# Decoder step with attention: token tiles stationary in the value projection, values stationary in attention, outputs kept transposed

## The edit

Values are projected in four chunks of 256 channels (two weight chunks): for each of 8 tiles of 128 tokens the tile is stationary and 256 weight columns stream, 24 matmuls for a tile. The result has tokens on partitions; ScalarE writes it out with the token's inverse root as its scale, which VectorE has turned before ("turn_roots"). The transposes of the values are gone. The sample's 8 new values are projected apart from the raw weights ("vnew"), in place of the last 8 columns of an item. In attention 64 value channels are stationary and the 128 turned weights stream, the two heads going to the two halves of the output partitions; the output keeps channels on partitions. The dilated softmax's division moves from the output to the weights ("share_out"), the norms of the outputs are sums by a matrix of ones, and the turning of the results is gone. The weight buffers become three slots in which the lo part overwrites the raw weights, with loads, splits and subtractions at listed steps. The dense stage has 11 buffers, of which the first is filled at the start of the last value chunk. Below, the core of the diff.

```diff
@@ -53,7 +53,13 @@
 
 OUT, UP = D_MODEL // 256, D_FF // 256
 PIECES = OUT + 2 * UP
-SLOTS = 10
+SLOTS = 11
+
+TILES = SEQ // P
+VSLOTS = 12
...
-PROMPT_AT = [(9, 20, 18), (17, 32, 30), (28, 44, 42), (40, 50, 48), (54, 68, 66), (64, 80, 78), (75, 92, 90), (86, 95, 94)]
+PROMPT_AT = [(9, 24), (18, 28), (30, 48), (40, 52), (54, 72), (64, 76), (78, 96), (86, 96)]
+
+WEIGHTS = [("k", 0, 0), ("k", 1, 1), ("v", 1, 2), ("v", 0, 0), ("k", 2, 1), ("k", 3, 0), ("v", 3, 2), ("v", 2, 1)]
...
-        kv = [(c, k, j) for k in (SB, DIL) for c, j in (
-            ("k", 0), ("k", 1), ("v", 0), ("k", 2), ("v", 1), ("k", 3), ("v", 2), ("v", 3))]
+        kv = [(c, k, j) for k in (SB, DIL) for c, j in (("k", 0), ("k", 1), ("v", 0), ("k", 2), ("k", 3), ("v", 1))]
         self.chunks = q + kv
         self.first_item = {}
         n = 0
         for c, (what, k, j) in enumerate(self.chunks):
             self.first_item[c] = n
-            n += 1 if what == "q" else 3
+            n += {"q": 1, "k": 3, "v": TILES}[what]
...
-                final = pp == 2 * PAIRS - 1
-                for r in range(1 if final else 3):
-                    put(v_in + r, "vturn", pp, r)
-                for h in range(2):
-                    for part in range(1 if final else 2):
-                        put(value, "value", pp, h, part)
+                if value < 96:
+                    put(value, "value", pp)
+        for k in (SB, DIL):
+            for g in range(2):
+                put(48 * k + (8, 32)[g], "vnew", k, g)
...
-        for step in (("vturn", last, 2), ("so_new", DIL), ("vturn", last, 1), ("result", SB), ("so_add", DIL), ("own", DIL),
-                     ("result_out", SB), ("ahead",), ("value", last, 0, 1), ("natural", DIL), ("value", last, 1, 1),
-                     ("out", 0), ("norm", DIL, 1), ("norm", DIL, 0), ("out", 1)):
+        put(93, "dv", 2)
+        put(94, "so_new", DIL)
+        put(95, "so_add", DIL)
+        put(95, "own", DIL)
+        put(93, "squares", SB)
+        put(94, "norm", SB)
+
+        for step in (("ahead",), ("out", 0, 0), ("out", 0, 1), ("natural", DIL), ("value", 2 * PAIRS - 2), ("value", 2 * PAIRS - 1),
+                     ("squares", DIL), ("out", 1, 0), ("norm", DIL), ("out", 1, 1)):
...
+            for s in range(VSLOTS):
+                self.steps.append(("vslot", c, s))
+                for tile in range(TILES):
+                    if (3 * KC * (tile + 1) - 1) // (2 * KC) == s:
+                        self.steps.append(("item", c, tile))
+                self.steps += after[m]
+                m += 1
...
+    raw_loads_at, splits_at, lows_at = {}, {}, {}
+    for k in (SB, DIL):
+        k0, k1, v0, k2, k3, v1 = (plan.chunk_of[x] for x in (
+            ("k", k, 0), ("k", k, 1), ("v", k, 0), ("k", k, 2), ("k", k, 3), ("v", k, 1)))
+        n = 8 * k
+        raw_loads_at["chunk", k0] = [n + 1, n + 2]
+        raw_loads_at["chunk", k1] = [n + 3]
+        raw_loads_at["chunk", v0] = [n + 4]
+        raw_loads_at["chunk", k2] = [n + 5, n + 6]
+        raw_loads_at["chunk", k3] = [n + 7]
+        splits_at["item", k0, 1] = [n + 1]
+        splits_at["item", k0, 2] = [n + 2]
+        splits_at["item", k1, 0] = [n + 3]
+        splits_at["item", v0, 2] = [n + 4]
+        splits_at["item", k2, 0] = [n + 5]
+        splits_at["item", k2, 1] = [n + 6]
+        splits_at["item", k3, 0] = [n + 7]
+        if k == SB:
+            raw_loads_at["chunk", v1] = [8]
+            splits_at["item", v1, 2] = [8]
+        lows_at["item", k0, 1] = [n + 1]
+        lows_at["vnew", k, 0] = [n + 2, n + 3]
+        lows_at["item", v0, 2] = [n + 4]
+        lows_at["item", k2, 0] = [n + 5]
+        lows_at["vnew", k, 1] = [n + 6, n + 7]
+    lows_at["item", plan.chunk_of["v", SB, 1], 2] = [8]
...
+                    if s in raw_loads_at:
+                        sp.wait_ge(acc_done, plan.first_item[c])
+                        for n in raw_loads_at[s]:
+                            load_weights(n)
...
+                if s == ("chunk", plan.chunk_of["v", DIL, 1]):
+                    sp.wait_ge(acc_done, plan.first_item[s[1]])
+                    sp.dma_start(d["w"][:, 0, :], a["w_rest"][0]).then_inc(cx.piece_loaded[0], 16)
                 if s[0] == "ahead":
 
                     sp.wait_ge(acc_done, plan.items)
-                    for n in range(SLOTS):
+                    for n in range(1, SLOTS):
...
-            def low(c):
-                pool.wait_ge(hi_done, c - KEYS_AT + 1)
-                pool.tensor_tensor(out=t["w_lo"][:, c % 2, :], in0=t["w_raw"][:, c % 2, :],
-                                   in1=t["w_hi"][:, c % 2, :].bitcast(F32), op=ALU.subtract).then_inc(low_by_pool, 1)
+            def low(n):
+                what, k, j, slot = loads_of[n]
+                pool.wait_ge(hi_done, n + 1)
+                if what == "v":
+                    wait_made(pool, ("vnew", k, j // 2))
+                pool.tensor_tensor(out=w_parts[:, slot, 0, :], in0=w_raw[:, slot, 0, :], in1=w_parts[:, slot, 1, :].bitcast(F32),
+                                   op=ALU.subtract).then_inc(low_by_pool, 1)
...
+            def value_slot(c, s):
+
+                what, k, g = chunks[c]
+                if s == 0:
+                    wait_low(pe, c)
+                one, two = load_slot["v", k, 2 * g], load_slot["v", k, 2 * g + 1]
+                w_lo, w_hi = (w_parts[:, one:two + 1:two - one, x, :].rearrange("p s (k n) -> p s k n", k=KC) for x in range(2))
+                for n in range(2 * KC * s, 2 * KC * (s + 1)):
+                    tile, kc, part = n // (3 * KC), n % (3 * KC) // 3, n % 3
+                    i = plan.first_item[c] + tile
+                    if kc == 0 and part == 0:
+                        wait_out(pe, i - 2)
+                    x, w = ((x_hi, w_hi), (x_lo, w_hi), (x_hi, w_lo))[part]
+                    last = pe.matmul(acc[:, i % 2, 0:2 * P], x[:, kc, tile * P:(tile + 1) * P], w[:, :, kc, :],
+                                     start=(kc == 0 and part == 0), stop=(kc == KC - 1 and part == 2))
+                    if kc == KC - 1 and part == 2:
+                        last.then_inc(acc_done, 1)
+
+            def new_values(k, g):
+
+                m_ps = free_bank(("vnew", k, g))
+                pe.wait_ge(sample_normed, 1)
+                for j in range(2):
+                    what = ("v", k, 2 * g + j)
+                    pe.wait_ge(w_loaded[load_slot[what]], 16 * slot_loads[load_number[what]])
+                for kc in range(KC):
+                    for n in range(4):
+                        w = w_raw[:, load_slot["v", k, 2 * g + n // 2], 0, :].rearrange("p (k n) -> p k n", k=KC)
+                        last = pe.matmul(m_ps[n * 32:n * 32 + TS, 0:HD], u["x_new"][:, kc, :], w[:, kc, n % 2 * HD:(n % 2 + 1) * HD],
+                                         start=(kc == 0), stop=(kc == KC - 1))
+                last.then_inc(misc_done, 1)
...
-            def value(pp, h, part):
+            def value(pp):
 
                 k, j = pair(pp)
-                pe.wait_ge(copied, 4 * pp + 2 * h + part + 1)
-                wait_copied(pe, ("vturn", pp, part))
-
-                pe.wait_ge(o_copied, 2 * pp)
-                if pp == 2 * PAIRS - 1:
-
-                    pe.wait_ge(logits, 2 * PAIRS)
-                for c in range(part * 4, part * 4 + 4):
-                    last = pe.matmul(value_sums(pp, h), u["wT"][:, h, c, :],
-                                     u["V"][:, pp % 2, c, h * HD:(h + 1) * HD], start=(c == 0), stop=(c == QT - 1))
-                if part:
-                    last.then_inc(o_done, 1)
+                pe.wait_ge(copied, 4 * pp + 4)
+                wait_out(pe, plan.last_item("v", k, j // 2))
+                if pp:
+                    pe.wait_ge(o_copied, pp)
+                out = value_sums(pp)
+                for c in range(QT):
+                    for h in range(2):
+                        last = pe.matmul(out[h * HD:(h + 1) * HD, :], u["V"][:, c, j % 2 * P + h * HD:j % 2 * P + (h + 1) * HD],
+                                         u["wT"][:, pp % 2, h, c, :], start=(c == 0), stop=(c == QT - 1))
+                last.then_inc(o_done, 1)
...
-            def v_turn(pp, r):
-                k, j = pair(pp)
-
-                pe.wait_ge(acc_out, plan.last_item("v", k, j) + (r > 0))
-                m_ps = free_bank(("vturn", pp, r))
-                if r < 2:
-                    for b in range(4):
-                        x = (r * 4 + b) * P
-                        last = pe.transpose(m_ps[:, b * P:(b + 1) * P], u["VT"][:, x:x + P], t["ident"])
-                else:
-                    last = pe.transpose(m_ps[0:TS, 0:P], u["VT"][:, SEQ:T], t["ident"])
-                last.then_inc(small["vturn", pp, r][1], 1)
...
             def natural(k):
 
                 m_ps = free_bank(("natural", k))
                 pe.wait_ge(owned, k + 1)
-                for c in range(PAIRS):
```

(138 more changed lines are left out.)

303 lines of the change are left out of this document (135 added, 168 removed).

## The program it belongs to

```python
def _qkv(x, g, w):
    b, t = x.shape[:2]
    proj = _rmsnorm(x, g) @ w
...
def _sb_attend(q, k, v, mask, sb_bias):
    z = jnp.einsum('bqhd,bkhd->bhqk', q.astype(jnp.float32), k.astype(jnp.float32)) * (q.shape[-1] ** -0.5)
    z = z + sb_bias.astype(jnp.float32)[None, :, None, None]
    log_1m = jnp.where(mask, jax.nn.log_sigmoid(-z), 0.0)
    excl = lax.cumsum(log_1m, axis=3, reverse=True) - log_1m
    a = jnp.where(mask, jnp.exp(jax.nn.log_sigmoid(z) + excl), 0.0)
    return jnp.einsum('bhqk,bkhd->bqhd', a, v.astype(jnp.float32)).astype(q.dtype)
...
def _dilated_prompt(q, k, v, rel_bias):
...
    for window, dil in DILATED_PATTERNS:
...
        logits = jnp.where(valid[None, :, None, None], logits, -jnp.inf)
        lse = jax.nn.logsumexp(logits, axis=-1)
        p = jnp.exp(logits - lse[..., None])
        o = jnp.einsum('bnrhqk,bnkrhd->bnqrhd', p, vw)
...
def _finish(x, o_a, o_b, g_sb, g_dil, w_out, g_mlp, w_up, w_down):
    flat = lambda o: o.reshape(o.shape[:2] + (-1,))
    mixed = jnp.concatenate([_rmsnorm(flat(o_a), g_sb), _rmsnorm(flat(o_b), g_dil)], axis=-1) @ w_out
    x = x + mixed
    hdn = jax.nn.relu(_rmsnorm(x, g_mlp) @ w_up)
    return x + jnp.square(hdn) @ w_down
...
def reference(x_prompt, x_sample, cache_sb_k, cache_sb_v, cache_win_k, cache_win_v, page_table,
              rel_bias, g_attn, w_in, sb_bias, g_out_sb, g_out_dil, w_out, g_mlp, w_up, w_down, g_final):
...
        qa, ka, va, qb, kb, vb = _qkv(x, g_attn[l], w_in[l])
        o_a = _sb_prompt(qa, ka, va, sb_bias[l])
        o_b = _dilated_prompt(qb, kb, vb, rel_bias)
        x = _finish(x, o_a, o_b, g_out_sb[l], g_out_dil[l], w_out[l], g_mlp[l], w_up[l], w_down[l])
...
        qa, ka, va, qb, kb, vb = _qkv(xs, g_attn[l], w_in[l])
...
        o_a = _sb_sample(qa, ka, va, k_past, v_past, sb_bias[l])
...
        o_b = _dilated_sample(qb, k_buf, v_buf, rel_bias)
...
```

## Where the time went without the edit

| | |
|---|---|
| time, median of 3 runs | 525.78 us (521.83 to 525.87) |
| profiled execution, span of the slowest core (core 4) | 526.5 us |
| spans of the 8 cores in it | 515.0 to 526.5 us |
| TensorE busy | 476.0 us (90%) |
| VectorE, ScalarE, GpSimd busy | 198.9, 135.3, 103.6 us |
| TensorE busy in 60 to 90 us of the span | 21.88 of 30 us (VectorE 24.10) |
| TensorE busy in 120 to 360 us | 234.41 of 240 us |
| TensorE busy in 380 to 390 us (attention to dense stage) | 7.65 of 10 us |
| TensorE turning the results before the output projection | 4.4 us |
| sample's outputs made natural (four wide matmuls for each kind) | 2.9 us |
| GpSimd's subtraction for one chunk's lo part | 2449 ns |
| raw weight chunk (512 KB), issue to landing, median | 5.9 us |

### Its profile

How to read it: one execution, slowest core, us unless ns; L and a number is a source line. 1 busy time by engine, 2 the same in 40 slices (tenths; PEclk the granted TensorE clock), 3 DMA queues, 4 the chain that set the end, 5 groups by cost and what they waited for, 6 DMA issues and landing times. The chain is left out here.

```text
span 526.5 us, 11334 instructions; the slowest of 8 cores (515.0 to 526.5 us)
## 1 busy us (share of the span) xinstructions
PE 476.0 (90%) x4206; PEld 435.9 (83%) x4206; DVE 198.9 (38%) x385; ACT 135.3 (26%) x282; POOL 103.6 (20%) x84
## 2 busy tenths in 40 slices
PE   1559697989999999999989999998989999999995
PEld 1459575878989989888869888897889999999995
DVE  1468677677658527123041222611101322200002
ACT  1264430525343251304222132143331000000001
POOL 1043551322401320432261610300000000000000
PEclk9868997999999999999989999999789999999999
DMA  6573974436382652253958656014999999987001
GB/s 155 146 260 108 232 227 131 159 73 211 91 246 80 196 177 82 86 158 108 252 123 199 183 166 148 19 50 93 334 332 344 340 338 335 333 294 264 1 1 42
DMA packets 29706, 93.69 MB, mean 178 GB/s; under 512 B 7080, under 2 KB 14504, under 8 KB 24744
## 3 DMA queue, kind: packets, MB, share of 16 engines
q1 hardware_dynamic: 23880, 74.92, 46.5%
q0 software_dynamic: 4800, 17.53, 11.4%
q10 hardware_dynamic: 976, 0.53, 0.4%
HBM read 91.39 MB, written 10.16 MB: 193 GB/s over the span
## 5 line engine op out<-in xcount | busy, mean ns | idle before, releaser
L610 PE MATMUL both_acc<-pr_x_parts,pr_w_hi 128*128 128x344 f32 x768 | 191.3, 334 | 4.0 <-DVE at_KT L1193 4.0
L610 PEld LDWEIGHTS both_acc<-pr_x_parts,pr_w_hi 128*128 128x128 f32 x768 | 131.5, 192 | 15.9 <-issue 13.8
L610 PE MATMUL both_acc<-pr_x_parts,pr_w_lo 128*128 128x344 f32 x384 | 123.1, 323 | 0.0
L610 PEld LDWEIGHTS both_acc<-pr_x_parts,pr_w_lo 128*128 128x128 f32 x384 | 73.1, 191 | 0.2
L494 POOL TENSOR_TENSOR pr_w_lo<-pr_w_raw,pr_w_hi 128x1024 fp32r<-128x1024 f32 x15 | 36.7, 2449 | 92.5 <-ACT pr_w_hi L903 92.4
L950 ACT ACTIVATE at_wT<-at_turned 128x512 f32<-128x512 f32 x32 | 19.1, 597 | 78.9 <-PE at_turned L643 78.9
L601 PE MATMUL both_acc<-at_kT,qu_w_query 128*128 128x136 f32 x128 | 21.4, 342 | 12.2 <-DMA qu_w_query<-in_w_in 8.3
L601 PEld LDWEIGHTS both_acc<-at_kT,qu_w_query 128*128 128x128 f32 x128 | 21.1, 251 | 12.8 <-issue 12.6
L1193 DVE TENSOR_TENSOR at_VT<-both_acc,pr_root 128x344 f32<-128x344 f32 x24 | 12.2, 510 | 50.1 <-PE both_acc L610 44.5
L1570 ACT ACTIVATE de_square<-de_x 128x136 f32<-128x136 f32 x8 | 2.1, 308 | 108.9 <-DVE de_x L1582 108.9
L1542 PE MATMUL de_third<-de_h,de_w 128*128 128x136 f32 x256 | 30.0, 279 | 0.0
(11 more groups left out here) (207 smaller groups left out, 647.4 us busy)
## 6 DMA issues: line engine op xcount, KB each, us to landing
de_w<-in_w_rest SPq DMA_DIRECT2D x36, 1024.0 KB, 12.1
pr_w_raw<-in_w_in SPq DMA_DIRECT2D x16, 512.0 KB, 5.9
qu_w_query<-in_w_in SPq DMA_DIRECT2D x8, 512.0 KB, 11.4
at_stay<-by_distance SPq DMA_DIRECT2D x8, 512.0 KB, 9.8
out<-in_win_k SPq DMA_DIRECT2D x8, 510.0 KB, 7.0
out<-in_win_v SPq DMA_DIRECT2D x8, 510.0 KB, 6.6
fi_x<-in_xT SPq DMA_DIRECT2D x8, 344.0 KB, 10.6
at_ring<-in_win_k SPq DMA_DIRECT2D x4, 512.0 KB, 3.6
```

The costliest lines, as they stand in the source:

```text
L610: last = pe.matmul(acc[:, i % 2, 0:BANK], w[:, kc, :], x[:, kc, cols], start=(kc == 0 and part == 0), stop=(kc == KC - 1 and part == 2))
```

## Measured

Run time went up by 2.8%.

The changed kernel takes 539.72 us (median of 5 runs, 539.22 to 541.64), the kernel before 525.87 us beside it (521.83 to 528.14). The ratio is 1.0277 with a 95% interval of 1.0226 to 1.0328: it is 2.8% slower. The ratio leaves out executions in which the cores of one die took over 1% longer than the other's at a lower granted clock; both profiled executions are of that kind by a little (die medians 533.6 and 526.4 us for the changed kernel, 515.8 and 523.7 us for the one before), though neither is slower than the others of its kernel. The profiled execution has a span of 537.7 us on its slowest core (core 2), and TensorE is busy for less of it: 460.1 us against 476.0 us before.

The account below looks back on a forecast made before the run. The prediction took TensorE as the bound, busy 57.76 of 60 us. Its terms, +1 - 11.5 - 6.5 - 15 + 5 + 2 = -25 us, with 6 us of new waits, gave 507 us, range 498 to 518.

Parts of the forecast that it names:

- 25 us of work: TensorE's list in the attention stage: net -25 us after the work that goes and the work that comes.
- 6 us of waits: New waits at the value chunks: a late weight chunk load, then two subtractions of 2449 ns; 6 us given back.
- the strongest way to a slower kernel: Three in-place weight slots: TensorE waits some 5 us at each of eight chunks, 40 us, ending at 541 us.
- projection of keys and values: TensorE's projection: 768 matmuls of 256 columns cost about 91 us where 576 cost 90 us; +1 us.
- weighted sums: Attention on TensorE: 64 stationary columns at an estimated 60 ns; 256 instructions fall from 30 to 15 us.
- transposes of the values: On TensorE, these go: 9.6 us and about 2 us for their 8-token pieces; -11.5 us in the sum.
- turning of the results, sample's natural layout: On TensorE, 4.4 us of turning and most of 2.9 us of layout go; 6.5 us together.
- new values: On TensorE, 256 narrow instructions for the sample's new values come, at 20 ns each; +5 us.
- norms: On TensorE, the norms come as added work; +2 us.
- time to spare: From 240 to 300 us VectorE is busy 13.69 of 60 us, so work moved to it should cost little.

## Looking back

### Why the prediction was wrong

**The main cause.** The kernel is slower because the store of the sample's 8 new values of the dilated half, 16 KB, is issued on SyncE's DMA queue behind ten weight loads of 1 MB for the next stage, and the attention stage's block ends for no engine until that store has landed. SyncE waits 25.9 us for it, and TensorE stands still for 21.3 us in the mean of the cores, where the kernel before had 4.0 us at that place: 17.3 us lost, with all else done. With the same store at the same moment on ScalarE's queue the kernel takes 520.48 us instead of 539.72 us, 19.2 us less, and TensorE stands still for 2.5 us there, 18.8 us less; that is 0.9913 of the kernel before. And the kernel before, with nothing of the change but its own last store put behind the loads, takes 547.82 us instead of 524.72 us.

**The step that failed.** The prediction came to 507 us by taking 25 us of work out of TensorE's list and adding 6 us of waits, at the new values and the weight chunks. It never asked what the end of the stage waits for, and so put the wait there at nothing; it cost 17.3 us. The diff shows it: the new store stands at the step "natural" of the dilated half, which comes behind "ahead", the step that issues the loads, and the last line of SyncE's block waits for it. The kernel before waited for a store there as well (the last values'), but issued it just ahead of the loads. The prediction saw the strongest way to a slower kernel in the three weight slots, with TensorE waiting some 5 us at each of eight chunks, which would end at 541 us. The measured 539.72 us lies near that by chance: on no core does TensorE wait for a subtraction in the attention stage, and for a projection weight it waits 0.69 us on core 5 and 0.28 us on core 0, at the new values.

**The work that goes from TensorE: less than said.** The prediction had 25 us less. TensorE's busy time in the attention stage falls by 14.7 us in the mean of the cores, from 312.3 to 297.6 us. Counted from each instruction's start to the next one's, or to its own end where TensorE then idles, so that the parts add up to the busy time, these are the parts:

| TensorE in the attention stage, mean of 8 cores, us | predicted change | before | after |
|---|---|---|---|
| projection of keys and values | +1 | 196.2 | 200.3 |
| weighted sums | -15 | 29.3 | 15.5 |
| transposes of the values | -11.5 | 8.5 | 0 |
| turning of the results, sample's natural layout | -6.5 | 4.2 | 0.6 |
| new values | +5 | 0 | 4.0 |
| norms | +2 | 0 | 1.8 |
| all the rest | 0 | 74.2 | 75.4 |

The weighted sums came nearly as said, 13.8 us less. They were put at 60 ns an instruction, and take 16.0 us for 256 instructions on core 2, 62 ns each, against 115 ns before. The Trainium skill states, in "TensorEngine Tiling (Array Packing)", under "When to Use Tiling", that a left operand of 64 columns allows two column tiles; the fall to about half agrees, though no run here separates that from the shorter load of 64 stationary columns. Three terms were mis-sized. The projection of the values was put at some 119 ns for a matmul of 256 columns (768 in 91 us); it runs at 123 ns, and the whole projection takes 4.1 us more and not 1. The transposes were taken from the busy time of their group, 9.6 us, and 2 us beside it, which count the stretches in which an instruction overlaps with its neighbours; they held up the list for 8.5 us. And of the 6.5 us for results and layout 3.6 us lie in the stage; most of the rest, the turning of the dilated result, lay behind its last matmul. Some of what is missing goes with the granted clock, which is 0.962 in the stage against 0.972: two cores before had a clock of 0.979 in it and were busy for 309.1 and 310.0 us, and the one core of the changed kernel at 0.979 for 293.0 us, 16.5 us less and not 14.7.

**The waits that come: the size was near, the place was wrong.** 6 us were predicted, at the new values and the weight chunks. The stage's idle time rises from 17.2 to 26.9 us in the mean (329.5 less 312.3, and 324.5 less 297.6), 9.7 us, and what of it ends with an instruction of VectorE rises from 12.4 to 21.6 us. The prediction took VectorE, busy for 13.69 of 60 us, to have time to spare; that did not keep it from being late. TensorE's longest waits on core 7 from 90 us to the end of the stage, first of the kernel before:

```profile
PE both_scores L628 <- DVE at_take L1209: 2.7, 1, 2.7
PE at_sample L700 <- DVE at_kT L1241: 1.7, 1, 1.7
PE at_sample L761 <- DMA at_ring<-in_win_v: 1.5, 1, 1.5
```

and the same of the changed kernel:

```profile
PE both_scores L730 <- DVE at_take L1317: 3.4, 1, 3.4
PE at_sample L784 <- DVE at_logit L1410: 3.0, 1, 3.0
PE both_acc L698 <- DVE at_KT L1301: 2.9, 1, 2.9
PE at_sample L784 <- DVE at_kT L1348: 2.3, 3, 1.3
PE both_scores L909 <- DVE keep_o L1482: 1.9, 1, 1.9
```

What is new in the list is for VectorE: its logits of the sample (3.0 us), its writing out of keys (2.9 us), its scaling of the outputs (1.9 us). For the logits the timelines of core 7 show how it comes. VectorE writes them 7.3 us after TensorE's scores end in both kernels, but the work in TensorE's list between the scores and the step that waits took 8.0 us before and takes 4.7 us now. So TensorE comes sooner to a point where VectorE is as late as it was. For the wait for `at_take`, which the kernel before had too, VectorE is not the origin:

```profile
315.54 3.76 POOL L604 TENSOR_TENSOR at_stay<-at_stay,pr_pad 128x896 f32<-128x896 f32 x2 [13.95 <-DMA at_stay<-by_distance]
...
319.47 1.23 DVE L1317 SCALAR_TENSOR_TENSOR at_take<-both_scores,at_stay 128x1024 f32<-128x1024 f32 x1 [9.45 <-POOL at_stay L604]
```

VectorE had itself waited 9.45 us for GpSimd, and GpSimd for the load of the bias rows. Which of these waits a later step or an earlier load would remove was not tried.

**What stays of the gain.** With the store on ScalarE's queue the attention stage is 6.9 us shorter than before (322.6 against 329.5 us in the mean) and the end of it 1.5 us (2.5 against 4.0 us), and the dense stage gives 2.8 us back (144.2 against 141.4 us). In the trace of that kernel VectorE waits 10.85 us for the residual on the slowest core. Its load is now issued once the stage has ended, behind the weight loads in time, where it was issued behind the first two of them before. TensorE waits for it there for 1.76 us, and over the eight cores for 0.9 to 3.4 us, 2.4 us in the mean, where it did not wait before; that is most of the 2.8 us. Together the three are 5.6 us, beside the measured 4.2 us (524.72 less 520.48). So even without the hole the forecast of 507 us was too low, by about 13 us: the work taken out of the attention stage was 15 us in place of over 20, over half of it came back as waits, nearly all for VectorE, and some more by the residual's late load.

### What to carry to other kernels

Before costing the work of a change, list what the end of each stage waits for, and look at where in its queue each of those transfers is issued: a 16 KB store behind 10 MB of loads for the next stage lands when they have, here 33 us after the first was issued. Put what a stage's end must see ahead of the prefetch, or on another queue, and judge a prefetch by what it stands in front of. And when work is taken out between fixed steps, expect the other engines' chains to become the waits, also those of engines that are mostly idle: 9.7 of 14.7 us came back here. A group's busy time overstates what taking it out gives, where its instructions overlap with their neighbours; the distance between starts tells it.

### What the runs showed of the hardware

In these runs a store waited behind what its own queue held, and far less behind what the other queue held. With ten loads of 1 MB in flight from SyncE's queue at some 330 GB/s, a 16 KB store on the same queue had SyncE wait 25.9 us, and the same store on ScalarE's queue 5.4 us. The Trainium skill states, in "DMA: Bandwidth & Descriptors", under "Issuing engines are not separate DMA queues", that DMAs of different issuing engines interleave on the same 16 DMA engines, and that this saves only the time to initiate them. The first agrees with these runs. On the second the runs differ, and they decide: for a small transfer that would stand behind large ones, another queue saved 19 us of the kernel's time.

A short wait of TensorE can cost more than itself. Stretches of the kernel with the store on ScalarE's queue, core 5, around a wait of 2.99 us that ends at 206.03 us (length, TensorE's busy time, granted clock, DMA share, GB/s):

```profile
198.00:202.00 4.00, 4.00 (x55) 1.00 0.00 0
202.00:206.00 4.00, 0.93 (x7) 1.00 0.00 0
206.00:210.00 4.00, 3.97 (x48) 0.56 0.80 159
```

TensorE was busy for 0.93 of 4 us, and in the 4 us behind it the granted clock was 0.56, that is almost all at 1.2 GHz, while it was busy for 3.97 us. What that costs shows in the 16 matmuls of the value projection behind the wait:

```profile
192.36 2.16 PE L697 MATMUL both_acc<-pr_w_parts,pr_x_parts 128*128 128x256 f32 x16
194.45 1.13 PE L729 MATMUL both_scores<-at_KT,at_q 64*128 64x512 f32 x4
...
207.42 3.76 PE L697 MATMUL both_acc<-pr_w_parts,pr_x_parts 128*128 128x256 f32 x16
210.97 1.05 PE L744 MATMUL at_turned<-keep_consts,at_take 128*128 128x128 f32 x4
```

They hold TensorE for 3.55 us, where 16 of them took 2.09 us before the wait, 1.5 us beside the 3 us of the wait. The wait at this place, 2.99 us long, is new with the change, and in the changed kernel the granted clock of the stretch from 2 to 4 us behind it is 0.50 on all eight cores. Not every such wait is followed by a fall: in the changed kernel, on core 7, a wait of 2.89 us ends at 164.40 us, with TensorE busy for 1.15 of the 4 us before, and the clock stays at 1.00:

```profile
160.40:164.40 4.00, 1.15 (x10) 1.00 0.05 17
164.40:168.40 4.00, 3.95 (x59) 1.00 0.97 227
```

The Trainium skill states, in "TensorE: Matmul & The Clock Gate", under "What's actually happening", that the gate is set by how busy TensorE has been recently; the rows with the fall agree.
